# Sums of six adaLN groups by ones as weights, with x tiles scaled by ScalarE

## The edit

For groups 1, 2, 3, 4, 5 and 7 the sums are taken otherwise. ScalarE rounds `acc` to `acc_hi`, VectorE subtracts to `acc_lo` (in the place of `acc`), and TensorE uses a tile of ones as weights with 512 columns of each moving, one unit later than before, which leaves the sums as rows, the same in all partitions, in the banks `ps_c` and `ps_d`. VectorE transposes 32x32 blocks of them into `acc` and adds the bias in four parts of 32 partitions. Group 6 keeps its sixteen one-column products. In all seven groups ScalarE now scales the x tiles, two in each of two units, and rounding and low parts come one unit later; READY is 9. `ones_r` is made at the start and has a place of its own.

```diff
@@ -41,7 +41,9 @@
 ADA_NUM, ADA_DEN = 4, 5
-READY = 8
+READY = 9
+
+WIDE = (1, 2, 3, 4, 5, 7)
 
@@ -258,6 +260,7 @@
         acc = at("acc", [P, GROUPS, 2, CW], F32, r_hi)
+        acc_lo = at("acc_lo", [P, GROUPS, 2, CW], F32R, r_hi)
         x_sq = at("x_sq", [P, D], F32, r_hi + 16 * K)
@@ -281,10 +284,10 @@
         ident = at("ident", [P, P], F32, region(512))
-        ones = at("ones", [P, P], F32, region(512))
-        r_mask = region(512)
-        mask = at("mask", [P, P], F32, r_mask)
-        ones_r = at("ones_r", [P, P], F32R, r_mask)
+        r_ones = region(512)
+        ones = at("ones", [P, P], F32, r_ones)
+        ones_r = at("ones_r", [P, P], F32R, r_ones)
+        mask = at("mask", [P, P], F32, region(512))
         cols = at("cols", [P, P], F32, region(512))
@@ -301,6 +304,9 @@
         ada_ring = at("ada_ring", [P, RING, 2, CW], F32, r_scr)
+
+        acc_hi = {g: at(f"acc_hi{g}", [P, 2, CW], F32R, r_hi + (g + 2) * 4 * K if g + 2 < GROUPS else r_scr + 8 * K)
+                  for g in WIDE}
         wf = at("wf", [P, KT, HEADS], F32, r_scr)
@@ -364,6 +370,7 @@
         colsum, mod_rdy, h_rnd, h_rdy = sem("colsum"), sem("mod_rdy"), sem("h_rnd"), sem("h_rdy")
+        sums_hi, sums_lo, modc_rdy = sem("sums_hi"), sem("sums_lo"), sem("modc_rdy")
         first_modc, first_mod = sem("first_modc"), sem("first_mod")
@@ -561,8 +568,24 @@
 
+            def round_sums(g):
+                if g == GROUPS - 1:
+                    act.wait_ge(ada_used, ada_done(GROUPS * ADA_T - 1))
+                else:
+                    act.wait_ge(ada_used, ada_done((g + 1) * ADA_T - 1))
+                act.activation(acc_hi[g][:], acc[:, g], ACT.Copy).then_inc(sums_hi, 1)
+
+            def mod_tiles(g, kks):
+                act.wait_ge(modc_rdy, g)
+                if g == 1:
+                    act.wait_ge(xt_rdy, KT // 2)
+                for kk in kks:
+                    part = xt[:, g * KPG + kk].rearrange("p t d -> p (t d)")
+                    act.activation(part, part, ACT.Identity, bias=modc[:, 0, kk:kk + 1], scale=modc[:, 1, kk:kk + 1]
+                                   ).then_inc(mod_rdy, 1)
+
             def round_h(g):
-                act.wait_ge(mod_rdy, g)
+                act.wait_ge(mod_rdy, g * KPG)
                 part = slice(g * KPG, (g + 1) * KPG)
@@ -588,6 +611,8 @@
             act.dma_start(bf_col[:], b_f.rearrange("(a b) -> a b", b=1)).then_inc(bf_in, 16)
+            act.wait_ge(consts, 3)
+            act.activation(ones_r[:], ones[:], ACT.Copy).then_inc(ones_rdy, 1)
             for t in range(NT):
@@ -681,7 +706,13 @@
                 for g in range(1, GROUPS):
+                    if n == group_last(g) + 1 and g in WIDE:
+                        round_sums(g)
+                    if n == group_last(g) + 4:
+                        mod_tiles(g, range(KPG // 2))
                     if n == group_last(g) + 5:
+                        mod_tiles(g, range(KPG // 2, KPG))
+                    if n == group_last(g) + 6:
                         round_h(g)
@@ -725,8 +756,6 @@
                         act.activation(gate[:], gate[:], ACT.Sigmoid).then_inc(gate_rdy, 1)
-                if n == N_R:
-                    act.activation(ones_r[:], ones[:], ACT.Copy).then_inc(ones_rdy, 1)
                 if n + 2 in RSUM_AT:
@@ -779,7 +808,18 @@
                 bias = cols[:, 0:2 * KT].rearrange("p (s k) -> p s k", s=2)
-                st.did(dve.tensor_tensor(modc[:, :, part], found, bias[:, :, k0:k1], ALU.add))
+                if k0 // KPG in WIDE:
+
+                    turned_sums = acc[:, k0 // KPG]
+                    for i, rows in enumerate((ps_c, ps_d)):
+                        st.did(dve.transpose(turned_sums[:, i], rows[:]))
+                    st.sync()
+                    for q in range(P // 32):
+                        own = slice(q * 32, q * 32 + 32)
+                        found = turned_sums[own].rearrange("p s (k b) -> p s k b", k=KPG)[:, :, :, q * 32]
+                        st.did(dve.tensor_tensor(modc[own, :, part], found, bias[own, :, k0:k1], ALU.add))
+                else:
+                    st.did(dve.tensor_tensor(modc[:, :, part], found, bias[:, :, k0:k1], ALU.add))
                 st.sync()
@@ -789,17 +829,16 @@
 
-            def mod_tiles(g):
+            def mod_group(g):
                 if g > 1:
-                    dve.wait_ge(mod_rdy, g - 1)
+                    dve.wait_ge(mod_rdy, (g - 1) * KPG)
                 else:
                     dve.wait_ge(h_rdy, 3)
-                mod_columns(g * KPG, (g + 1) * KPG, ps_c, g + 2)
-                st.sync()
-                dve.wait_ge(xt_rdy, KT // 2)
-                for k in range(g * KPG, (g + 1) * KPG):
-                    ins = mod_tile(k)
-                ins.then_inc(mod_rdy, 1)
+                mod_columns(g * KPG, (g + 1) * KPG, ps_c, g + 2, modc_rdy, g)
+
+            def low_sums(g):
+                dve.wait_ge(sums_hi, WIDE.index(g) + 1)
+                dve.tensor_tensor(acc_lo[:, g], acc[:, g], acc_hi[g][:].bitcast(F32), ALU.subtract).then_inc(sums_lo, 1)
 
@@ -807,7 +846,7 @@
                 dve.wait_ge(h_rnd, g + 4)
-                dve.wait_ge(mod_rdy, g)
+                dve.wait_ge(mod_rdy, g * KPG)
                 low_part(g * KPG, (g + 1) * KPG)
@@ -1080,9 +1119,11 @@
                 for g in range(1, GROUPS):
+                    if n == group_last(g) + 1 and g in WIDE:
+                        low_sums(g)
                     if n == group_last(g) + 3:
-                        mod_tiles(g)
-                    if n == group_last(g) + 6:
+                        mod_group(g)
+                    if n == group_last(g) + 7:
                         low_tiles(g)
@@ -1212,22 +1253,31 @@
             def first_sums(kks):
+                pe.wait_ge(ones_rdy, 1)
                 for kk in kks:
                     for s in range(2):
-                        ins = pe.matmul(first_columns(s, kk), acc[:, FIRST_ACC, s, kk * P:(kk + 1) * P], ones[:],
+                        ins = pe.matmul(first_columns(s, kk), acc[:, FIRST_ACC, s, kk * P:(kk + 1) * P],
+                                        ones_r[:].bitcast(F32),
                                         start=False, stop=True, skip_group_check=True)
             def sum_ada(g):
-                pe.wait_ge(ada_used, ada_done((g + 1) * ADA_T - 1))
                 if g > 1:
-                    pe.wait_ge(mod_rdy, g - 1)
+                    pe.wait_ge(modc_rdy, g - 1)
                 else:
                     pe.wait_ge(first_modc, 2)
+                if g in WIDE:
+                    pe.wait_ge(sums_lo, WIDE.index(g) + 1)
+                    for s, rows in enumerate((ps_c, ps_d)):
+                        pe.matmul(rows[:], ones_r[:], acc_hi[g][:, s], start=True, stop=False)
+                        ins = pe.matmul(rows[:], ones_r[:], acc_lo[:, g, s], start=False, stop=True)
+                    ins.then_inc(colsum, 1)
+                    return
+                pe.wait_ge(ada_used, ada_done((g + 1) * ADA_T - 1))
                 for s in range(2):
                         ins = pe.matmul(ps_c[:, s * KPG + kk:s * KPG + kk + 1], acc[:, g, s, kk * P:(kk + 1) * P],
-                                        ones[:, 0:1], start=True, stop=True)
+                                        ones_r[:, 0:1].bitcast(F32), start=True, stop=True)
                 ins.then_inc(colsum, 1)
@@ -1359,7 +1409,7 @@
                 for g in range(1, GROUPS):
-                    if n == group_last(g):
+                    if n == group_last(g) + (g in WIDE):
                         sum_ada(g)
@@ -1379,8 +1429,6 @@
                         pe.wait_ge(rg_rdy, 2 * q)
-                    else:
-                        pe.wait_ge(ones_rdy, 1)
                     for i, bank in enumerate((ps_c, ps_d)):
```

## The computation

```python
def reference(x, c, w_ada, b_ada, norm_w, w_in, ...):
    mod = jnp.dot(jax.nn.silu(c), w_ada) + b_ada
    shift, scale, gate_res = jnp.split(mod, 3, axis=-1)
    h = _rms(x) * norm_w
    h = h * (1.0 + scale[:, None, :]) + shift[:, None, :]
    proj = jnp.einsum('bsd,de->bse', h, w_in)
    ...
    g = jax.nn.sigmoid(jnp.einsum('bsd,de->bse', h, w_gate) + b_gate)
    ...
    merged = g_a * y_a + g_r * y_r
    out = jnp.einsum('bsd,de->bse', merged, w_out)
    return x + gate_res[:, None, :] * out
```

## Baseline

| what | before |
|---|---|
| median of 3 runs | 2599.47 us (2599.22 to 2601.16) |
| the profiled execution's own time | 2599.82 us |
| its span | 2597.9 us |
| TensorE products busy | 2556.7 us, 98% |
| VectorE busy | 1908.8 us, 73% |
| ScalarE busy | 1227.8 us, 47% |
| moved by DMA | 700.82 MB, mean 270 GB/s |
| chain that ended last | TensorE 97%, DMA 2%, VectorE 1% |

### Its profile

One profiled execution on the slowest core, in us unless ns is written; L12 is line 12 of the kernel. 1 busy time (PEld: TensorE's weight loads), 2 busy tenths in 40 slices (PEclk: granted clock), 3 DMA queues, 4 the chain that ended last, 5 costly groups with the idle time before them and its releaser, 6 DMA issues.

```text
span 2597.9 us, 30848 instructions
## 1 busy us (share of the span) xinstructions
PE 2556.7 (98%) x11591; PEld 2124.5 (82%) x11591; DVE 1908.8 (73%) x1885; ACT 1227.8 (47%) x1437; POOL 40.0 (2%) x58
## 2 busy tenths in 40 slices
PE   4999999999999999999999999999999999999999
PEld 4888888888888888888888888888888888888887
DVE  6889999899888666775666666668787878754544
ACT  4554333333333456654665665544444344533333
POOL 0000000000000000220000000000000000000000
PEclk9999999999999999999999999999999999999999
DMA  9999999999998666556666666689898989667675
GB/s 373 368 332 345 329 351 339 338 351 337 349 338 302 175 199 188 160 159 189 198 192 200 197 193 201 198 296 352 312 348 313 348 313 349 213 210 226 210 226 171
DMA packets 353338, 700.82 MB, mean 270 GB/s; under 512 B 26547, under 2 KB 32933, under 8 KB 352933
## 3 DMA queue, kind: packets, MB, share of 16 engines
q1 hardware_dynamic: 352816, 698.74, 80.2%
q10 hardware_dynamic: 372, 0.12, 0.0%
HBM read 694.55 MB, written 4.21 MB: 269 GB/s over the span
## 4 chain that ended last, share of the span: by engine, by line
PE 97%; DMA 2%; DVE 1%; issue 0%; SPq 0%; ACT 0%; DVEq 0%
PE ps_acc L1176 31%; PE ps_acc L1187 31%; PE ps_acc L1178 31%; DMA ada_first<-in_w_ada 1%; PE ps_t L1306 1%; DVE acc L771 0%; PE ps_c L1229 0%; PE ps_t L1260 0%; DMA land<-in_w_gate 0%; PE ps_t L1315 0%; PE ps_t L1253 0%; PE ps_t L1341 0%; PE ps_c L1268 0%; PE ps_t L1238 0%; PE ps_t L1240 0%; PE ps_d L1278 0%
## 5 line engine op out<-in xcount | busy, mean ns | idle before, releaser
L553 ACT ACTIVATE w_hi<-land 128x1024 fp32r<-128x1024 f32 x896 | 949.8, 1061 | 1269.7 <-PE ps_acc L1178 1015.2
L747 DVE TENSOR_TENSOR w_lo<-land,w_hi 128x1024 fp32r<-128x1024 f32 x896 | 1094.0, 1222 | 581.0 <-ACT w_hi L553 578.1
L1176 PE MATMUL ps_acc<-w_hi,h_hi 128*128 128x512 f32 x3060 | 1195.2, 391 | 0.3 <-ACT w_hi L553 0.3
L1178 PE MATMUL ps_acc<-w_hi,h_lo 128*128 128x512 f32 x3060 | 1191.0, 389 | 0.0
L1187 PE MATMUL ps_acc<-w_lo,h_hi 128*128 128x512 f32 x3060 | 818.7, 389 | 0.1
L1187 PEld LDWEIGHTS ps_acc<-w_lo,h_hi 128*128 128x128 f32 x3060 | 573.9, 188 | 121.5 <-DVE w_lo L747 1.8
L1176 PEld LDWEIGHTS ps_acc<-w_hi,h_hi 128*128 128x128 f32 x3060 | 574.5, 188 | 119.3 <-ACT w_hi L553 0.7
L1178 PEld LDWEIGHTS ps_acc<-w_hi,h_lo 128*128 128x128 f32 x3060 | 574.4, 188 | 118.0
L771 DVE SCALAR_TENSOR_TENSOR acc<-ada_ring,cvec,acc 128x1024 f32<-128x1024 f32 x217 | 277.6, 1279 | 8.0 <-DMA ada_ring<-in_w_ada 7.2
L1057 DVE SCALAR_TENSOR_TENSOR racc<-res_land,cvec,racc 128x1024 f32<-128x1024 f32 x124 | 158.6, 1279 | 1.6 <-DMA res_land<-in_w_ada 1.4
L910 DVE TENSOR_TENSOR store<-ps_acc,store 128x1024 f32<-128x1024 f32 x89 | 108.5, 1219 | 11.2 <-PE ps_acc L1187 11.0
(11 more groups left out here) (209 smaller groups left out, 1036.2 us busy)
## 6 DMA issues: line engine op xcount, KB each, us to landing
land<-in_w_in SPq DMA_DIRECT2D x384, 512.0 KB, 4.9
land<-in_w_gate SPq DMA_DIRECT2D x256, 512.0 KB, 4.6
ada_ring<-in_w_ada SPq DMA_DIRECT2D x224, 512.0 KB, 6.0
res_land<-in_w_ada SPq DMA_DIRECT2D x128, 512.0 KB, 7.7
land<-in_w_out SPq DMA_DIRECT2D x128, 512.0 KB, 4.4
land<-in_w_br_attn SPq DMA_DIRECT2D x64, 512.0 KB, 4.4
land<-in_w_br_rnn SPq DMA_DIRECT2D x64, 512.0 KB, 5.8
ada_first<-in_w_ada SPq DMA_DIRECT2D x32, 512.0 KB, 11.6
```

Source lines behind the costliest of these rows:

```text
L553: act.activation(w_hi[:, n % PARTS], land[:, n % LAND], ACT.Copy).then_inc(hi_rdy, 1)
L747: dve.tensor_tensor(w_lo[:, n % PARTS], land[:, n % LAND], w_hi[:, n % PARTS].bitcast(F32), ALU.subtract).then_inc(split_done, 1)
L1176: pe.matmul(ps_acc[:, par, t], l_hi(kk, t), w_hi[:, n % PARTS, kk], start=first and kk == 0, stop=False)
L1178: ins = pe.matmul(ps_acc[:, par, t], l_lo(kk, t), w_hi[:, n % PARTS, kk], start=False, stop=False)
```

## Timing with the edit

The edit hardly moved the run time (-0.19%).

The changed kernel takes 2594.96 us (median of 21 runs, 2594.24 to 2596.66), the kernel before 2600.0 us in the same comparison (21 runs, 2599.22 to 2601.26). The ratio is 0.9981, with a 95% interval of 0.9974 to 0.9987: 5.0 us or 0.19% faster. The gain is small but clear of the noise: the slowest run of the changed kernel (2596.66) is faster than the fastest run of the kernel before. The profiled execution took 2595.1 us, its span is 2593.3 us against 2597.9.

A forecast was written before the change was run, and what follows sets the result against it. The prediction took TensorE's queue to bound the adaLN stretch. Saving 0.94 us a group, 5.6 us for six groups, from 2599.5 us gave 2593.9 us, range 2592.4 to 2597.5, with VectorE's added work expected to cause no delay.

The forecast's parts named there:

- The bound: adaLN stretch: TensorE has no idle time (140.0 of 140 us busy), so a saving on its queue shortens the end one for one.
- The size of it: TensorE's insert for a group's sums: 1.84 us removed, 0.90 us added, saving 0.94 us a group, 5.6 us for six.
- I expect its split weights to stay in time: VectorE in the adaLN stretch: 8 to 13 us idle in 140 us and sums one unit later, so no delay to TensorE.
- the 1 to 2 us of the estimate: VectorE's net added work in each changed group, after losing four x tiles (about 1.4 us), in pieces spread over several units.
- The way to the other side: Added VectorE work lands between two weight splits; TensorE waits some 1.5 us or more a group, giving 2602 us; slower 0.04.
- The later readiness: Units may use a group after 9 units instead of 8: reorders units but leaves their number; no time given.
- The sum: Whole kernel: 2599.5 us before, less 5.6 us for six groups, gives 2593.9 us.
- a gain of more than 0.2%: Whole kernel faster by more than 5.2 us, against an expected gain of 5.6 us; chance 0.55, within 0.2% 0.41.

## Review

### Why the prediction was nearly right, and which step failed

Some words first. Before and after, TensorE works through units of twelve products, a unit every 2.72 us; the last four, its low part, take the low weights, which VectorE makes just ahead of them (its weight split). An insert is what TensorE does between two units for a group's sums. A late step is a unit that is longer because its low weights came late. Both are read from one profiled execution of each kernel, between 100 and 900 us.

**The bound.** The prediction said that TensorE's own queue sets the time in the adaLN stretch, and that what is taken from it comes off the end. That held. With the six groups' sums put back to sixteen one-column products, and all else of the change kept, the kernel took 2598.99 us, against 2594.96 us for the change and 2600.0 us before. This is the main cause of the outcome: a group's sums take 0.91 us of TensorE's queue instead of 1.84 us, and over the seven groups the inserts fall from 12.86 to 7.28 us, 5.58 us less. With the four products of each of the six groups done twice, the inserts came to 12.71 us and the kernel took 2598.71 us. The saving needs the tiles' move to ScalarE beside it: with the wide sums kept and the x tiles scaled by VectorE again, only 2.3 of the 5.0 us were left (2597.7 us).

**The size of it.** 0.94 us a group was forecast, from the insert at 831 us and from the sums of the same form that the kernel takes for the residual gate; 0.93 was measured in each of the six groups. Each one-column product comes with a load of 128 columns of weights, and the sixteen start 0.112 us apart, half of the 0.227 us from one product of 512 columns to the next at a granted clock of 1.00. That it is the load that sets this price is read from the form of the work; no run varied the load alone. The Trainium skill, "TensorE: Matmul & The Clock Gate", LDWEIGHTS (loading the stationary operand), puts a load at its number of columns over 1.2, an estimate of 107 ns for 128 columns; the trace's 112 ns from start to start is near that. By the Trainium skill, the same page, Back-to-back issue gap, products of 512 columns come about 131 ns apart in a stream of loads and products, and about 216 ns apart when isolated; the trace, a stream, has 227 ns and does not agree with the first figure, and the sums here go by the measured one.

**The step that failed: "I expect its split weights to stay in time".** The prediction put the cost of VectorE's added work at nothing. The low weights stayed in time behind five groups and came late behind two. VectorE gained a subtraction (1.22 us), two turns (0.71 and 0.68 us) and three more additions (0.73 us for four against 0.16 us for one), and lost 1.38 us for four x tiles: 1.8 us more a group, within the 1 to 2 us of the estimate. The error was to hold this against VectorE's idle time over 140 us instead of against the time between two weight splits. Behind the second group, in the kernel before, VectorE's timeline reads (start, us, instruction; a number in brackets is idle time before it):

```profile
282.33 1.23 DVE L747 TENSOR_TENSOR w_lo<-land,w_hi 128x1024 fp32r<-128x1024 f32 x1 [1.77 <-ACT w_hi L553]
283.47 0.16 DVE L782 TENSOR_TENSOR modc<-ps_c,cols 128x8 f32<-128x8 f32 x1
283.66 0.16 DVE L784 SCALAR_TENSOR_TENSOR modc<-modc,cols 128x4 f32<-128x4 f32 x1
283.86 1.38 DVE L790 TENSOR_SCALAR xt<-xt,modc 128x256 f32<-128x256 f32 x4
285.16 1.28 DVE L771 SCALAR_TENSOR_TENSOR acc<-ada_ring,cvec,acc 128x1024 f32<-128x1024 f32 x1
286.36 1.22 DVE L910 TENSOR_TENSOR store<-ps_acc,store 128x1024 f32<-128x1024 f32 x1
287.49 1.22 DVE L747 TENSOR_TENSOR w_lo<-land,w_hi 128x1024 fp32r<-128x1024 f32 x1
```

In the changed kernel:

```profile
281.42 1.22 DVE L776 TENSOR_TENSOR w_lo<-land,w_hi 128x1024 fp32r<-128x1024 f32 x1
282.55 0.71 DVE L815 STREAM_TRANSPOSE acc<-ps_c 128x512 f32<-128x512 f32 x1
283.19 0.68 DVE L815 STREAM_TRANSPOSE acc<-ps_d 128x512 f32<-128x512 f32 x1
283.89 0.73 DVE L820 TENSOR_TENSOR modc<-acc,cols 32x8 f32<-32x8 f32 x4
284.66 0.16 DVE L824 SCALAR_TENSOR_TENSOR modc<-modc,cols 128x4 f32<-128x4 f32 x1
284.74 1.28 DVE L800 SCALAR_TENSOR_TENSOR acc<-ada_ring,cvec,acc 128x1024 f32<-128x1024 f32 x1
285.94 1.22 DVE L949 TENSOR_TENSOR store<-ps_acc,store 128x1024 f32<-128x1024 f32 x1
287.07 1.21 DVE L776 TENSOR_TENSOR w_lo<-land,w_hi 128x1024 fp32r<-128x1024 f32 x1
```

The low weights end at 288.28, and TensorE's low part that needs them starts at 288.34 instead of 287.97:

```profile
285.25 1.07 PE L1228 MATMUL ps_acc<-w_lo,h_hi 128*128 128x512 f32 x4
288.34 1.20 PE L1228 MATMUL ps_acc<-w_lo,h_hi 128*128 128x512 f32 x4 [0.21 <-DVE w_lo L776]
```

From the end of one split to the start of the next it is 4.4 us here, against 3.9 before: the tiles' 1.38 us left this piece and the turns and additions came in. The subtraction stands earlier, at 277.35: between 274 and 283 us VectorE had 2.1 us idle in the kernel before and has none now. The same piece takes 3.3 us or less behind the other changed groups; behind the second and third a finished sum of products is also moved out of its bank (the `store` of 1.22 us). Two more low parts wait for VectorE, at 294.13 and 299.87. After each of the three waits the second product starts 0.34 us behind the first instead of 0.23, so that six units in a row are longer, the five behind the first by 0.13 to 0.22 us. In all, late steps rose from 0.77 to 1.79 us, which takes 1.0 us from the gain. With VectorE's two turns left out of the computation (a piece of 3.1 us), no step was late and the kernel took 2593.36 us; with the x tiles given back to VectorE (5.9 us), late steps came to 4.63 us and the kernel took 2597.7 us.

**The way to the other side.** The prediction named this mechanism, added VectorE work between two weight splits, at 1.5 us or more in each group. It is real but stands behind two groups of seven, and costs 1.0 us beyond what the kernel before already lost. Its sum was also off: six times 1.5 us on top of 2593.9 is 2602.9, not 2602 us.

**The later readiness.** The prediction said that letting units use a group after 9 units in place of 8 reorders the units. That was wrong. The program's own planning function gives the same 121 jobs with the same bounds in the same order for 8 and for 9; the constant moved only a few later steps by one unit.

**The sum.** 2600.0 - 5.6 + 1.0 = 2595.4 us, measured 2594.96. The forecast of 2593.9 us missed the second term and lies 1.1 us low, inside its range. It also started from 2599.5 us, the median of three runs, where the longer comparison has 2600.0 us; the 0.5 us and the 0.4 us by which the kernel is faster than this sum nearly cancel, and what the 0.4 us are is not shown. The forecast gave 0.55 to a gain of more than 0.2%; the measured 0.19% is just under that bound, and the 1.0 us of late steps alone would have put it over.

### What to carry to other kernels

Here sixteen products of one column took 1.84 us of TensorE's queue and four of 512 columns 0.91 us: for a sum over partitions, try the ones as the weights and let the data move. Before work is put on an engine with "10 us idle in 140", find the longest piece between two of its deliveries to the critical engine, and add the work there: the average hid the two places where other work (moving a finished sum out of its bank, 1.22 us) falls into the same gap. When an engine gets new work, look for work to take from it at the same place: the wide sums alone gave 2.3 us, and 5.0 us together with the tiles' move to ScalarE. An insert that is made shorter on the critical engine also takes away time in which the feeding engine caught up.

### What was not expected of the hardware

Doing each group's four products twice added 5.43 us to the inserts in TensorE's queue and 3.75 us to the time, although the changed kernel shows TensorE busy for 139.89 of the 140 us from 290 to 430 us: the added products gave VectorE time to get ahead again. The busy time hides such waits: a product is shown as 0.39 us long and the next can start after 0.23 us, so that a unit that was 0.37 us longer left a gap of 0.21 us, and one that was 0.16 us longer showed none. A turn of 128x512 by VectorE took 0.71 us from one bank and 0.68 us from the other. The Trainium skill, "VectorE: DVE Perf Modes", The TRN2 errata, gives an addition of 512 float32 elements (512 + 151) / 0.96, an estimate of 691 ns; the turn, measured at 0.71 and 0.68 us, costs about the same as this estimate. ScalarE needs 0.59 us for an x tile of 128x256, VectorE 0.41 us, and yet the tiles are better placed on ScalarE, which is under half busy there (57.73 of 140 us): the kernel took 2594.96 us with them on ScalarE and 2597.7 us with them on VectorE.
